# Hybrid encoder block: the diagonal 32x32 blocks of the delta rule inverted on VectorE, one per partition

## The edit

The 32x32 diagonal blocks of all four 128-row chunks and 8 heads, 4 x 32 = 128 of them, are turned into one tile in which each partition holds one block (`gather_lanes`), and VectorE inverts them all by 31 column steps of two operations (`lane_column`); `scatter_lanes` turns the results back. TensorE joins 32 to 64 (`a5`, `b5`) and 64 to 128 (`a6`, `b6`) with products of 32 and 64 rows. The doubling by `y` and `z` stays for the first chunk alone. Decays, key turns and products of all chunks stand beside the key and value tiles, five lane steps beside the last of these, the other 26 beside the column tiles, all of which now come ahead of the recurrence. ScalarE scales keys and values head by head out of PSUM, with the sum of squares by an accumulating activation, where GpSimd and VectorE did it. ScalarE also writes the convolution's first tap out of PSUM, beside its copy for the other three. The ring is 4 and not 6 blocks, the raw slots 6 and not 10, and the slots added later are divided anew.

```diff
-RAW = 10
-RING = 6
-MORE_H, MORE_KV, MORE_KTOK, MORE_ATT, MORE_WORK = 8, 2, 2, 3, 4
+RAW = 6
+RING = 4
+MORE = {"h": 8, "kv": 2, "u": 1, "kdec": 1, "xd": 2, "att": 3, "work": 3, "whi": RING}
...
+HEAD_GROUPS = range(2)
+META_TURNS = [(f"{kind}{level}", 0) for level in range(1, META_LEVELS) for kind in "yz"]
+def beside_tiles():
+    def stages(kind, chunks, g):
+        return [("delta", kind, n, g) for n in chunks]
+    def turns(g, first, last):
+        return [("delta", stage, n, g) for stage, n in META_TURNS[first:last]]
+    lanes = [("gather",)] + [("lane", j) for j in range(SQUARE - 1)]
+    return {4: [("delta", "d", n, g) for n in range(NCH) for g in HEAD_GROUPS],
+            5: stages("k", (0, 1), 0),
+            6: stages("k", (2, 3), 0),
+            7: stages("k", (4,), 0) + [("rho", 0)] + stages("g", (0, 1), 0),
+            8: stages("g", (2, 3), 0) + turns(0, 0, 1),
+            9: stages("g", (4,), 0) + stages("k", (0,), 1) + turns(0, 1, 2),
+            10: stages("k", (1, 2), 1) + turns(0, 2, 3),
+            11: stages("k", (3, 4), 1) + [("rho", 1)] + turns(0, 3, 4),
+            12: stages("g", (0, 1), 1) + turns(0, 4, 6),
+            13: stages("g", (2, 3), 1) + turns(1, 0, 2),
+            14: stages("g", (4,), 1) + turns(1, 2, 4) + lanes[:1],
+            15: turns(1, 4, 6) + lanes[1:1 + LANES_BESIDE]}, lanes[1 + LANES_BESIDE:] + [("scatter",)]
+LANES_BESIDE = 5
+COLS_A_LANE = 2.6
+def recurrence():
+    def both(kind, n, behind):
+        return [(0, ("delta", kind, n, 0)), (behind, ("delta", kind, n, 1))]
+    order = []
+    for n in range(1, NCH):
+        if n > 1:
+            order += both("v", n, 500)
+            if n == LAST:
+                order += both("q", n, 300) + both("w", n, 300)
+            order += both("s", n, 1200)
+        order += [(900, ("delta", "a6", n, 0)), (900, ("delta", "b6", n, 0))]
+        if n == LAST:
+            order += both("r", n, 300)
+        order += both("p", n, 900)
+        if n < LAST:
+            order += both("a5", n + 1, 1000) + both("t", n, 900) + both("b5", n + 1, 1000)
+    order += both("o", LAST, 4500) + both("f", LAST, 1500)
+    return order
...
+    cols = col_steps()
+    early = [("delta", kind, n, g) for kind, n in (("v", 0), ("p", 0), ("t", 0), ("v", 1), ("s", 1)) for g in HEAD_GROUPS]
+    done = 0
+    for at, step in enumerate(cols):
+        todo.append(step)
+        while lanes and done * COLS_A_LANE <= at:
+            todo.append(lanes.pop(0))
+            done += 1
+        if at % 8 == 4 and early:
+            todo.append(early.pop(0))
+    assert not lanes and not early
+    todo += [("delta", kind, 1, g) for kind in ("a5", "b5") for g in HEAD_GROUPS]
+    side, order = own_steps(), recurrence()
...
-                            "y": lambda: (square, U[:c, g, j, :c], X[:c, g, j, :c])
-                                 if level < LEVELS - 1 else
-                                 (left[h2:c], U[:h2, g, j, h2:c], X[:h2, g, j, :h2]),
-                            "z": lambda: (square.rearrange("p (i t) -> p i t", i=2), XT[:c, g, j, :c],
-                                          Y[:c, g, j, :h2].unsqueeze(1).to_broadcast([c, 2, h2])) if level < last else
-                                 (left[:h2], Y[half_rows, g, j, :h2], XT[half_rows, g, j, h2:c]),
+                            "y": lambda: (box, U0[:c, g, j, :c], X0[:c, g, j, :c]),
+                            "z": lambda: (box.rearrange("p (i t) -> p i t", i=2), XT0[:c, g, j, :c],
+                                          Y0[:c, g, j, :h2].unsqueeze(1).to_broadcast([c, 2, h2]))
+                                 if level < META_LEVELS - 1 else
+                                 (left[:h2], Y0[:c, g, j, :h2], XT0[:c, g, j, h2:c]),
...
+            def join(stage_, n, pair):
+                key = (stage_, n, pair)
+                bank = use[key][0]
+                first, second = square(2 * pair), square(2 * pair + 1)
+                upper, lower = slice(0, OWN), slice(OWN, P)
+                if stage_ == "a5":
+                    pe.wait_ge(scattered, 1)
+                elif stage_ == "b5":
+                    wait_taken(pe, "a5", n, pair)
+                elif stage_ == "a6":
+                    pe.wait_ge(x_joined, n)
+                else:
+                    wait_taken(pe, "a6", n, 0)
+                    wait_taken(pe, "b5", n, 1)
+                for h in range(GH):
+                    at = GH * (n - 1) + h
+                    quarter, half_ = slice(SQUARE * h, SQUARE * (h + 1)), slice(OWN * h, OWN * (h + 1))
+                    if stage_ == "a5":
+                        mm = nc.tensor.matmul(ps[second, bank, quarter], U[first, at, second], X32[first, at, :],
+                                              start=True, stop=True)
+                    elif stage_ == "b5":
+                        mm = nc.tensor.matmul(ps[first, bank, quarter], Y32[second, h, :], XT32[second, at, :],
+                                              start=True, stop=True)
+                    elif stage_ == "a6":
+                        mm = nc.tensor.matmul(ps[lower, bank, half_], U[upper, at, lower], X64[:, h, :],
+                                              start=True, stop=True)
+                    else:
+                        mm = nc.tensor.matmul(ps[upper, bank, half_], Y64[lower, h, :], U[lower, at, lower],
+                                              start=True, stop=True)
                 mm.then_inc(filled[bank], 1)
...
             def kv_tile(j):
@@ -1109,8 +1235,17 @@
                     act.wait_ge(conv_done, j - 1)
                 bank = use["kv", j][0]
                 dst = cbuf[:, j % 2, CONV_K - 1:].rearrange("p (j t) -> p j t", j=2)
-                nc.scalar.activation(dst, ps[:, bank:bank + 2, 0:HALF], ACT.Identity,
-                                     bias=col[:, COL_KV + j:COL_KV + j + 1]).then_inc(taken[bank], 1)
+                src = ps[:, bank:bank + 2, 0:HALF]
+                nc.scalar.activation(dst, src, ACT.Identity, bias=col[:, COL_KV + j:COL_KV + j + 1])
+                if j == 0:
+                    act.wait_ge(taps_ready, 1)
+                if j >= 2:
+                    act.wait_ge(silu_done, j - 1)
+                tap = COL_CONV + CONV_K * j
+                nc.scalar.activation(cacc[:, j % 2, 0:CONV_K - 1], cbuf[:, j % 2, 0:CONV_K - 1], ACT.Copy)
+                dst = cacc[:, j % 2, CONV_K - 1:].rearrange("p (j t) -> p j t", j=2)
+                nc.scalar.activation(dst, src, ACT.Identity, bias=tap_bias[:, j:j + 1],
+                                     scale=col[:, tap:tap + 1]).then_inc(taken[bank], 1)
...
                 if kind == "k":
+                    wait_taken(act, "decays")
+                    if 2 <= n < LAST:
+                        wait_taken(act, "k", n - 2, g)
                     wait_filled(act, *key)
-                    if n < LAST:
-                        nc.scalar.activation(heads(ktok[n % 2], g, c, P), bank4(key, c, P), ACT.Copy)
-                    nc.scalar.activation(heads(ksq, g, c, P), bank4(key, c, P), ACT.Square).then_inc(taken[bank], 1)
+                    for j in range(4):
+                        head, src = 4 * g + j, ps[:c, bank, j * P:(j + 1) * P]
+                        if n < LAST:
+                            nc.scalar.activation(kdec[n][:c, g, j, :], src, ACT.Copy, scale=eg[:c, n, 1, head:head + 1])
+                        ins = nc.scalar.activation(key_squares(n, g, j, c), src, ACT.Square,
+                                                   accum_out=kss[:c, n, head:head + 1])
+                    ins.then_inc(taken[bank], 1)
                 elif kind == "v":
+                    act.wait_ge(knorm_ready[g], 1)
+                    if n >= 2:
+                        wait_filled(act, "p", n - 2, g)
+                    elif n == 1:
+                        wait_filled(act, "t", 0, g)
                     wait_filled(act, *key)
-                    nc.scalar.activation(heads(vtok, g, c, P), bank4(key, c, P), ACT.Copy).then_inc(taken[bank], 1)
+                    for j in range(4):
+                        head, src = 4 * g + j, ps[:c, bank, j * P:(j + 1) * P]
+                        ins = nc.scalar.activation(vtok[n % 2][:c, g, j, :], src, ACT.Copy,
+                                                   scale=knorm[:c, n, head:head + 1])
+                    ins.then_inc(taken[bank], 1)
...
+                elif stage_ == "a5":
+                    if g == 0:
+                        act.wait_ge(scattered, 1)
                     wait_filled(act, *key)
-                    w = c // 2
-                    nc.scalar.activation(heads(Y, g, c, w)[w:], bank4(key, c, w)[w:], ACT.Copy).then_inc(taken[bank], 1)
+                    lower = square(2 * g + 1)
+                    nc.scalar.activation(Y32[lower, :, :], square_bank(2 * g + 1, key), ACT.Copy).then_inc(taken[bank], 1)
+                    for q in (2 * g, 2 * g + 1):
```

(145 more changed lines are left out.)

284 lines of the change are left out of this document (149 added, 135 removed).

## The computation

```python
G_HEADS, G_DK, G_DV, CONV_K = 8, 128, 128, 4

def _gated_deltanet(...):
    qkv = silu(causal_depthwise_conv(concat([q, k, v]), conv_w))       # 4 taps
    ...
    o = _chunked_gated_delta_rule(qf, kf, vf, beta, log_a)

def _chunked_gated_delta_rule(q, k, v, beta, log_a):
    g = cumsum(log_a)                                                  # in each chunk
    decay = exp(where(i >= j, g_i - g_j, -inf))
    amat = eye + where(i > j, (k beta) k^T * decay, 0)                 # unit lower triangular
    u, w = triangular_solve(amat, [v beta, k beta exp(g)])
    for each chunk:
        v_new = u - w S
        o = (q exp(g)) S + (q k^T * decay) v_new
        S = S * exp(g_last) + (k exp(g_last - g))^T v_new
```

## Baseline

| | before |
|---|---|
| median of 3 runs | 523.85 us (520.9 to 532.88) |
| profiled execution, span | 523.0 us (slowest of 8 cores, 517.8 to 523.4) |
| PE busy | 457.0 us, 87% |
| PE weight loads | 343.5 us, 66% |
| DVE busy | 300.0 us, 57% |
| ACT busy | 124.7 us, 24% |
| POOL busy | 47.6 us, 9% |
| chain that ended last | PE 58%, DVE 18%, issue 17%, ACT 4% |
| HBM read | 83.68 MB |

### One profiled run, no edit

How to read it: one execution, slowest core, us unless ns; L and a number is a source line. 1 busy time by engine, 2 the same in 40 slices (tenths; PEclk the granted TensorE clock), 3 DMA queues, 4 the chain that set the end, 5 groups by cost and what they waited for, 6 DMA issues and landing times.

```text
span 523.0 us, 7691 instructions; the slowest of 8 cores (517.8 to 523.4 us)
## 1 busy us (share of the span) xinstructions
PE 457.0 (87%) x3057; PEld 343.5 (66%) x3057; DVE 300.0 (57%) x542; ACT 124.7 (24%) x229; POOL 47.6 (9%) x48
## 2 busy tenths in 40 slices
PE   5388999999997979888997998868997898999994
PEld 1388999989996878878983885635875433433431
DVE  4995656796566677697779564665664622100002
ACT  2305745453243510130030001422111100111100
POOL 1000000030000500050039000300000100000000
PEclk9999979999997889999999798999998988989997
DMA  7941412312132111151059992858322999999970
GB/s 228 273 147 49 133 41 86 115 42 82 41 103 100 40 40 42 38 159 47 2 158 274 331 344 101 266 148 247 105 81 76 290 324 343 318 317 351 332 242 20
DMA packets 24308, 84.69 MB, mean 162 GB/s; under 512 B 2817, under 2 KB 3201, under 8 KB 24273
## 3 DMA queue, kind: packets, MB, share of 16 engines
q1 hardware_dynamic: 24274, 84.21, 51.0%
HBM read 83.68 MB, written 0.26 MB: 161 GB/s over the span
## 4 chain that ended last, share of the span: by engine, by line
PE 58%; DVE 18%; issue 17%; ACT 4%; DMA 1%; POOL 0%; SPq 0%; POOLq 0%; DVEq 0%; ACTq 0%
PE ps L970 22%; PE ps L769 18%; PE ps L826 8%; PE ps L796 3%; PE ps L947 2%; DVE XT L1449 1%; DMA xin<-in_xseq 1%; PE ps L908 1%; DVE XT L1448 1%; DVE state L1512 1%; DVE dec L1459 1%; DVE st L1294 1%; DVE X L1450 1%; DVE low_wst L1357 1%; DVE U L1445 1%
## 5 line engine op out<-in xcount | busy, mean ns | idle before, releaser
L769 PE MATMUL ps<-hT,whi 128*128 128x264 f32 x544 | 108.1, 299 | 5.8 <-DVE hT L1368 3.6
L769 PEld LDWEIGHTS ps<-hT,whi 128*128 128x128 f32 x544 | 88.4, 198 | 7.3 <-DVE low_wst L1357 2.4
L769 PE MATMUL ps<-hT,low_wst 128*128 128x264 f32 x272 | 79.7, 293 | 0.0
L970 PE MATMUL ps<-X,U 128*128 128x128 f32 (+3 forms) x432 | 52.4, 267 | 11.1 <-DVE X L1450 10.2
L970 PEld LDWEIGHTS ps<-X,U 128*128 128x128 f32 (+3 forms) x432 | 46.3, 178 | 19.9 <-issue 18.4
L769 PEld LDWEIGHTS ps<-hT,low_wst 128*128 128x128 f32 x272 | 53.8, 198 | 0.0
L970 PE MATMUL ps<-Y,XT 128*128 128x128 f32 (+1 forms) x352 | 45.0, 280 | 1.7 <-issue 1.6
L970 PEld LDWEIGHTS ps<-Y,XT 128*128 128x128 f32 (+1 forms) x352 | 41.4, 193 | 3.8 <-issue 3.0
L1391 DVE SCALAR_TENSOR_TENSOR cacc<-cbuf,col,cacc 128x528 f32<-128x528 f32 x48 | 36.9, 769 | 1.7
L1357 DVE TENSOR_TENSOR low_wst<-wst,whi 128x1024 fp32r<-128x1024 f32 x29 | 35.2, 1221 | 2.8 <-ACT whi L1088 2.5
L796 PE MATMUL ps<-hT,whi 128*128 128x256 f32 (+1 forms) x96 | 33.9, 366 | 0.9 <-ACT cbuf L1112 0.9
(11 more groups left out here) (265 smaller groups left out, 690.8 us busy)
## 6 DMA issues: line engine op xcount, KB each, us to landing
wst<-in_wstream SPq DMA_DIRECT2D x66, 512.0 KB, 9.2
more_kv<-in_wstream SPq DMA_DIRECT2D x25, 512.0 KB, 9.8
more_h<-in_wstream SPq DMA_DIRECT2D x24, 512.0 KB, 11.1
more_whi<-in_wstream SPq DMA_DIRECT2D x18, 512.0 KB, 17.5
more_work<-in_wstream SPq DMA_DIRECT2D x8, 512.0 KB, 14.0
more_att<-in_wstream SPq DMA_DIRECT2D x6, 512.0 KB, 13.4
more_ktok<-in_wstream SPq DMA_DIRECT2D x4, 512.0 KB, 12.3
xin<-in_xseq SPq DMA_DIRECT2D x3, 512.0 KB, 8.7
```

The lines of the kernel that those rows point to most:

```text
L769: mm = nc.tensor.matmul(dst, w, v[:, k, at:at + n], start=start and m == 0, stop=stop and m == 2)
L970: mm = nc.tensor.matmul(dst, lhs, rhs, start=True, stop=True)
```

## Measured

Run time went down by 13.0%.

The changed kernel takes 455.4 us (median of 4 runs, 452.08 to 463.96) against 522.85 us in the same comparison: 0.870 of the time before, 95% interval 0.865 to 0.875, 13% faster. (In some executions one die ran at a lower granted clock, the 463.96 us for one; the ratios leave these out.)

The account below looks back on a forecast made before the run. TensorE was taken to bind from the key and value tiles to the recurrence's end. Projection ending at about 180 us, then about 142 us of work and 25 to 30 us of waits, plus the last 100 us: 450 us, range 433 to 470.

Parts of the forecast that it names:

- 80 us of TensorE removed, 10 to 15 us added, so 65 to 70 us net: Inverse building: the doubling's multiplications go, about 80 us of TensorE; 384 join records of 32 to 64 rows come, 10 to 15 us.
- The projection stage (the key and value tiles) ends at about 180 us instead of 158: Key and value tiles: decays, key turns and products of four chunks move here, about 19 us of TensorE; end at about 180 us.
- a slower clock: Risk named beside the sum, one of three that would give back 5 to 20 us.
- VectorE loses about 60 us and gets 35 us, in stretches where it is a third idle: VectorE: masks, subtractions and transposes go, about 60 us; 62 lane operations with gather and scatter come, 35 us.
- Column tiles and recurrence take 142 us of work and 25 to 30 us of waits: Behind the projection stage: 228 us of TensorE work become about 142, with 25 to 30 us of waits; recurrence ends near 350 us.
- The lane steps hide beside the column tiles: Lane operations, 0.4 to 0.5 us each, 25 to 30 us in all, run where VectorE is a third idle.
- a VectorE-bound stretch: Risk between the tiles and the join, one of three that would give back 5 to 20 us.
- The last 100 us are kept: After the recurrence: weight stream fills the DMA engines, TensorE 85 to 100% busy, so about 100 us should stay.
- The way to not faster: lane operations of over 1.5 us: Strongest counter-case: 62 strided broadcast lane operations, each with a wait, hold the join back some 75 us: 525 us.
- The convolution's first taps on ScalarE run beside TensorE's work: ScalarE gets 11 us of first taps and some 20 us of per-head copies, beside TensorE's work.

## Looking back

### Why the prediction was right

The prediction was 450 us, range 433 to 470; measured 455.4 us. The main cause is the one it named: the doubling that built the 128x128 inverses was TensorE's work in the stretch where TensorE sets the pace, and the change took it away. TensorE's busy time fell by 71.0 us and the span by 69.2. With levels 1 to 4 of the doubling (their products, and VectorE's operations between them) left out of the kernel before, and nothing put in their place, the time fell to 452.9 us from 523.3 us, and TensorE's busy time by 66.4 us. The other direction agrees: with the new joins made twice in the changed kernel, TensorE's busy time rose by 17.1 us (386.0 to 403.1) and the time by 17 us. That the forecast came within 6 us of the time is in part luck: several of its terms were off and cancelled. Step by step (a record is one matmul instruction in the trace):

- *80 us of TensorE removed, 10 to 15 us added, so 65 to 70 us net.* Measured 71.0 us net (457.0 to 386.0), by two errors that cancel. A record of the doubling cost 0.13 us over its whole stretch (66.4 us for the 512 left out), not the 0.11 us of a run of 16 in the chain; by that price the 80 us are about 91, an estimate. The 384 records of the joins were busy 20 us, 0.05 us each.
- *The projection stage (the key and value tiles) ends at about 180 us instead of 158.* It ended at 189.9 us, where before it was 154.7: 35 us more, not 22. TensorE's busy time there grew by 22.9 us, about the amount forecast, but not by moved work alone: the 816 products of 264 columns that both kernels have there were busy 9.4 us longer (119.7 against 110.3), at a granted clock of 0.92 against 0.96. The prediction named a slower clock as a risk and put it at nothing in its sum. The rest is 12.3 us more of idle time, 8.9 us of it in one gap in which TensorE waits for a 0.17 us operation of VectorE behind the gather's four transposes (7.9 us), a convolution and a split. With the gather moved behind that operation the gap was 3.5 us.
- *VectorE loses about 60 us and gets 35 us, in stretches where it is a third idle.* This step failed in what it was taken to mean, that VectorE's work goes unseen. What it got was about right, 33.0 us for lane steps, gather and scatter, but its place in the queue counts, as the gap shows. What it lost was 108 us, not 60: its busy time fell by 75.2 us (300.0 to 224.8) in spite of the 33.0 (the first taps, 7.9 us, are among what it lost).
- *Column tiles and recurrence take 142 us of work and 25 to 30 us of waits.* Measured 144.4 and 15.3 us. So the recurrence ended at 349.6 us, where 350 was forecast: 10 us late at its start, and 10 us less of waits.
- *The lane steps hide beside the column tiles.* The sum took it so, and a VectorE-bound stretch stood among what could give back 5 to 20 us. They do not hide. VectorE was busy 43.3 of the 50.4 us of these tiles and TensorE 39.8; with the 26 lane steps left out the stage took 40 us and the kernel 444.3 us, 11 us less. Moving the gather away from the gap brought only 3 us (452.0 us, with intervals that overlap), as VectorE stayed the slower engine up to the last column tile.
- *The last 100 us are kept.* They took 104.2 us. The bias rows of the first late norm are issued at the recurrence's end, and then landed in 13.5 us where it was 7.9; VectorE waited 15.9 us for them instead of 3.1, and TensorE was idle 7.7 us more there. What comes behind that norm kept its length, 73 to 76 us, in the kernels before, after and with the joins doubled. The new order is not what it takes for that: in the kernel before with levels 1 to 4 of the doubling left out the rows landed in 13.1 us, and VectorE waited 9.8 us for them. No run took the wait away, so its price in the end is read from the trace only.
- *The way to not faster: lane operations of over 1.5 us.* They took 0.34 us on average and 0.43 us for the longest, of 256 elements; with strided and broadcast operands that is about the 0.42 us of the 256-element operation of the kernel before from which the estimate was made.
- *The convolution's first taps on ScalarE run beside TensorE's work.* Put back on VectorE they left the time the same (453.9 us).

The joins are small products, and they cost more than their size suggests. Two runs of them in the changed kernel:

```profile
257.24 1.09 PE L1086 MATMUL ps<-X,U 32*32 32x32 f32 x32
...
271.77 1.14 PE L1092 MATMUL ps<-X,U 64*64 64x64 f32 x16
```

That is 0.034 us a record with 32 rows and columns and 0.071 us with 64, against 0.11 us in the run of 16 with 128: a quarter of the rows and of the columns still cost about a third. The Trainium skill, TensorE: Matmul & The Clock Gate, section "Wait — 56ns, not 53.3ns?", says that matmuls never start less than about 25 ns apart however few columns they have. The smaller products agree in kind: the last of these 32 takes about 0.19 us by itself, so they start 0.029 us apart.

### What to carry to other kernels

Replace work on the engine that sets the pace, and price the removed work by the busy time of its whole stretch, not by its best run in the chain; here TensorE's busy time was worth nearly 1:1 (66 us of it for 70 us of time, and 17 for 17). When the work goes to another engine, look at that engine's queue where it lands: an operation of 0.17 us behind 11 us of others stopped TensorE, and the stage of the column tiles took VectorE's time, as its work there was no smaller than TensorE's. A DMA share of 99% is no proof that the stream sets the end if its slots are freed by the compute engines: add compute work and see whether the share gives way.

### What the runs showed of the hardware

VectorE's transposes of 32x32 blocks cost by the elements in a partition and not by the partitions. The gather and one half of the scatter of the changed kernel, and the transposes of 512 elements of the kernel before (busy us, mean ns of one):

```profile
L1708 DVE STREAM_TRANSPOSE lane_n<-U 32x1024 f32<-32x1024 f32 x4 | 7.8, 1942 | 0.1
L1724 DVE STREAM_TRANSPOSE X<-lane_x 128x1024 f32<-128x1024 f32 x1 | 2.0, 1976 | 0.0
```

```profile
L1533 DVE STREAM_TRANSPOSE XT<-X 128x512 f32<-128x512 f32 x32 | 22.8, 711 | 1.1
```

Four on 32 partitions each took four times as long as one on 128. An element cost 1.9 ns in the gather and the scatter, 1.4 ns in the old form. The Trainium skill, Vector Engine (DVE) Microarchitecture Reference, section "3.8 The reshape front-end and per-opcode configuration", has the transpose sustain one element per cycle and lane; two forms that differ by a third in an element's time cannot both do so, and the measurement decides. Both new forms read or write with a stride; whether that is the reason was not tried.

TensorE came out of the 8.9 us gap at a lower granted clock. Windows of the changed kernel around it:

```profile
160.00:170.00 10.00, 9.59 (x95) 8.88 (x94) 7.45 (x14) 3.07 (x6) 0.00 (x0) 1.00 0.15 52
170.00:180.00 10.00, 2.79 (x29) 2.54 (x27) 9.76 (x8) 3.06 (x6) 0.00 (x0) 0.77 0.15 52
180.00:190.00 10.00, 6.67 (x45) 6.49 (x46) 4.44 (x15) 1.76 (x4) 0.00 (x0) 0.72 0.04 5
```

And two products of 264 columns behind it:

```profile
182.54 0.42 PE L859 MATMUL ps<-hT,low_wst 128*128 128x264 f32 x1
182.76 0.64 PE L859 MATMUL ps<-hT,whi 128*128 128x264 f32 x2
```

They start 0.22 us apart, the lower level of 1.2 GHz; ahead of the gap, and again from 185.4 us on, it was 0.12 to 0.13 us, the upper one of 2.4 GHz. The same section of the Trainium skill (TensorE: Matmul & The Clock Gate, "Wait — 56ns, not 53.3ns?") gives a start-to-start of the columns divided by the clock, with about 2.5 ns more at the upper level. By an estimate from it 264 columns take 0.22 us and 0.11 us: the trace agrees at the lower level and is about a tenth above at the upper one.

Small loads that are issued into a full weight stream land late, and how late differs: the ten bias rows of 128 KB took 7.9 us (median) in the kernel before and 13.5 us in the changed kernel. In the 15 us ahead of the first of them 9 blocks of 512 KB were issued in the kernel before and 13 in the changed one; 13 it was also in the kernel before with levels 1 to 4 of the doubling left out, where they took 13.1 us. The Trainium skill, DMA: Bandwidth & Descriptors, section "Queues, rings and completion order", says that each DMA engine takes the descriptors of one ring in their order, which fits; that the blocks ahead are the cause was not tried.
